# Conditioning columns of a hybrid decoder layer: 28 weight tiles go from VectorE to TensorE, and 16 KB per partition of SBUF from a copy of the conditions to two weight places

### What does this kernel compute?

```python
def _layer(x, c, ...):
    mod = (jax.nn.silu(c) @ w_ada + b_ada).reshape(bsz, N_MOD, 1, D_MODEL)
    sh1, sc1, gt1, sh2, sc2, gt2 = (mod[:, 0], ..., mod[:, 5])

    hn = _rmsnorm(x, g_norm1) * (1.0 + sc1) + sh1
    proj = hn @ w_in
    q, k, v, xl, gl = jnp.split(proj, [...], axis=-1)
    ...
    mix = jnp.concatenate([attn, lru], axis=-1) @ w_out
    x = x + gt1 * mix

    hn2 = _rmsnorm(x, g_norm2) * (1.0 + sc2) + sh2
    u = hn2 @ w_up
    uc, ffn_conv_new = _causal_dwconv(u, ffn_conv_prev, w_ffn_conv, b_ffn_conv)
    ug, uv = jnp.split(uc, 2, axis=-1)
    x = x + gt2 * ((jax.nn.gelu(ug) * uv) @ w_down)
```

### Which lines change?

Groups 13 to 19 become `ada` units like the others: their weights are laid out as for the others, the fills of `k0`, `v0`, `k1` and `v1` are three `ada` units each (before one or two of the three were `col` units), and the order of the groups in the fills becomes that of their numbers. VectorE's two reductions, the bias step, `c_all`, its load (2048 KB) and its ScalarE step are gone. Places 11 and 12 stay in the ring throughout. `shift2` and the 16 KB keep their own room.

```diff
-COLS = tuple(range(13, 20))
+COLS = ()
...
- 'k0': ('caa', 'caa', 'caa', 'caa'),
- 'v0': ('cca', 'cca', 'cca', 'cca'),
- 'k1': ('cca', 'cca', 'cca', 'cca'),
+ 'k0': ('aaa', 'aaa', 'aaa', 'aaa'),
+ 'v0': ('aaa', 'aaa', 'aaa', 'aaa'),
+ 'k1': ('aaa', 'aaa', 'aaa', 'aaa'),
...
- 'v1': ('cca', 'cca', 'cca', 'cca'),
+ 'v1': ('aaa', 'aaa', 'aaa', 'aaa'),
...
-OPENS = {11: INDEX["col", COLS[-1], MT - 1], 12: INDEX["col", COLS[-1], MT - 1],
-         **{6 + part: INDEX["v", 1, part] for part in range(KK)}}
+ALWAYS = FIXED + (11, 12)
+OPENS = {**{6 + part: INDEX["v", 1, part] for part in range(KK)}}
...
-UNTIL = {6: before_norm(0), 7: before_norm(4), 8: before_norm(8), 9: before_norm(12), 11: 30, 12: 30,
+UNTIL = {6: before_norm(0), 7: before_norm(4), 8: before_norm(8), 9: before_norm(12),
...
-        free = {s: had.get(s, -1) for s in FIXED}
+        free = {s: had.get(s, -1) for s in ALWAYS}
...
-        c_all = sb("c_all", [P, 2, KK, CW])
-        shift2 = tmp("shift2", [P, KT, QS])
-        temps.close()
-        junk = sb("junk", [P, 2 * KT * QS], mybir.dt.bfloat16)[:, 0:KK * CW]
+        sb("places_11_and_12", [P, 2 * KK * CW])
+        shift2 = sb("shift2", [P, KT, QS])
...
-                    if u == C_ALL_AT:
-                        used(sync, early_unit(11))
-                        used(sync, early_unit(12))
-                        sync.dma_start(c_all[:], c_all_d).then_inc(sem("c_all_loaded"), 16)
...
-                    dve.scalar_tensor_tensor(junk, flat(raw[SLOT[u]]), 1.0, flat(c_all[:, 0]), ALU.mult, ALU.mult,
-                                             accum_out=mod[:, MT * g + part, 0:1])
...
-                    dve.scalar_tensor_tensor(flat(w_lo[SLOT[u]]), flat(raw[SLOT[u]]), 1.0, flat(c_all[:, 1]), ALU.mult, ALU.mult,
-                                             accum_out=mod[:, MT * g + part, 1:2]).then_inc(sem("col_made"), 1)
```

More of the change, by code:

```diff
@@ L197, in unit @@
                 later(1, "a1", g - 4)
-        if kind in ("ada", "col") and g == 19 and part == MT - 1:
+        if kind == "ada" and g == 19 and part == MT - 1:
             later(MODS_AT, "mods")
-    rest = {"a": [(mod_kind(g), g, part) for g in range(8, 24) if g not in COLS for part in range(KT // KK)],
-            "c": [("col", g, part) for g in COLS for part in range(MT)]}
+    rest = {"a": [(mod_kind(g), g, part) for g in range(8, 24) if g not in COLS for part in range(KT // KK)], "c": []}
     def fill(kinds):
@@ L226, in norm_steps @@
             now("lru_setup")
-        if n == 35:
-            now("c_all")
     for k in range(KT):
@@ L465, in dout @@
         return nc.dram_tensor(name, shape, F32, kind="ExternalOutput").ap()
-    weights = {"ada": din("w_ada_t", [24 - len(COLS), 4, P, KK, CW]), "col": din("w_ada_cols", [len(COLS), MT, P, KK, CW]), "in": din("w_in_t", [10, 4, P, KK, CW]), "out": din("w_out_t", [4, 4, P, KK, CW]),
+    weights = {"ada": din("w_ada_t", [24 - len(COLS), 4, P, KK, CW]), "in": din("w_in_t", [10, 4, P, KK, CW]), "out": din("w_out_t", [4, 4, P, KK, CW]),
                "up": din("w_up_t", [2 * FG, 4, P, KK, CW]), "down": din("w_down_t", [4, FG, P, KK, CW])}
@@ L469, in build_program @@
     x_d, xo_d, c_d = din("x_t", [P, KT, T]), din("x_own_t", [P, KT, QS]), din("c_t", [P, KT, 2])
-    c_all_d = din("c_rows", [P, 2, KK, CW])
     vec_d, con_d, mask_d, fvec_d = din("vecs", [P, NV]), din("consts", [P, NCONST]), din("lru_masks", [P, SEQ + CORES]), din("ffn_vecs", [P, NF])
@@ L1065, in norm1 @@
                     act.activation(c8[:, 1, :], lam, ACT.Relu, scale=-1.0).then_inc(sem("c8_parts"), 1)
-                def conditions(_):
-                    act.wait_ge(sem("c_all_loaded"), 16)
-                    act.activation(c_all[:], c_all[:], ACT.Silu).then_inc(sem("c_all_ready"), 1)
                 def norm_in(k):
@@ L1267, in _ @@
                 each(act, high, unit_part,
-                     {"c_all": conditions, "xsq": x_squares, "norm1": norm1, "hnf": norm_in, "conv0": first_lru_tap, "gate_r": take_r,
+                     {"xsq": x_squares, "norm1": norm1, "hnf": norm_in, "conv0": first_lru_tap, "gate_r": take_r,
                       "gate_i": take_i, "root": root, "turn": turn, "ghi": lru_high, "qnorm": query_norm, "ksq": key_squares,
@@ L1286, in _ @@
                 dve.tensor_scalar(idx[:], pt[:], float(P), const("row", 1), ALU.mult, ALU.add).then_inc(sem("idx_ready"), 1)
[L1288 to L1295, removed]
-                    dve.scalar_tensor_tensor(junk, flat(raw[SLOT[u]]), 1.0, flat(c_all[:, 0]), ALU.mult, ALU.mult,
-                                             accum_out=mod[:, MT * g + part, 0:1])
-                def sample_col(u):
-                    kind, g, part = UNITS[u]
-                    dve.scalar_tensor_tensor(flat(w_lo[SLOT[u]]), flat(raw[SLOT[u]]), 1.0, flat(c_all[:, 1]), ALU.mult, ALU.mult,
-                                             accum_out=mod[:, MT * g + part, 1:2]).then_inc(sem("col_made"), 1)
[L1303 to L1314, removed]
                 def low(u):
@@ L1405, in value_rows @@
                     dve.sem_inc(sem("vs_ready"), 1)
[L1407 to L1410, removed]
                 def x_norm(k):
@@ L1618, in mods @@
                 def mods(_):
[L1620 to L1623, removed]
+                    e = ("turn", (mod_kind(19), 19))
+                    dve.wait_ge(short_taken(e), SHORT[e][3])
                     pairs, shift = a2s[:, :, 0:2], mod[:, 48:64, :]
@@ L1686, in _ @@
                       "oc": page_values, "ocs": page_sums, "znew": new_scores, "zns": new_cum, "cnew": new_args, "onew": new_values, "oslo": sample_low,
-                      "mods": mods, "x2acc": add_squares2, "x2pre": scale2, "h2": norm2, "hn2lo": norm2_low, "taps": taps, "glu": glu, "gatedlo": gated_low}, col_halves)
+                      "mods": mods, "x2acc": add_squares2, "x2pre": scale2, "h2": norm2, "hn2lo": norm2_low, "taps": taps, "glu": glu, "gatedlo": gated_low})
             @block.gpsimd
@@ L1784 @@
     shared = {
-        "w_ada_t": np.delete(units(a["w_ada"][0]), COLS, axis=0),
-        "w_ada_cols": np.ascontiguousarray(a["w_ada"][0].T.reshape(24, MT, P, KK, CW)[list(COLS)]),
+        "w_ada_t": units(a["w_ada"][0]),
         "w_in_t": units(a["w_in"][0]), "w_out_t": units(a["w_out"][0]),
@@ L1817 @@
             "c_t": feature_major(np.stack([a["c_prompt"][0], a["c_sample"][c]])),
-            "c_rows": np.ascontiguousarray(np.broadcast_to(np.stack([a["c_prompt"][0], a["c_sample"][c]]), (P, 2, D))).reshape(P, 2, KK, CW),
             "vecs": np.ascontiguousarray(np.concatenate(parts, axis=1)),
```

### Where does the old version spend its time?

One profiled execution on the slowest core, in us unless ns is written; L12 is line 12 of the kernel. 1 busy time (PEld: TensorE's weight loads), 2 busy tenths in 40 slices (PEclk: granted clock), 3 DMA queues, 4 the chain that ended last, 5 costly groups with the idle time before them and its releaser, 6 DMA issues.

```text
span 1106.3 us, 15301 instructions; the slowest of 8 cores (1091.5 to 1106.3 us)
## 1 busy us (share of the span) xinstructions
PE 1002.2 (91%) x4992; PEld 639.9 (58%) x4992; DVE 788.3 (71%) x926; ACT 613.2 (55%) x678; POOL 181.6 (16%) x114
## 2 busy tenths in 40 slices
PE   3789999769999799899899998999999999999998
PEld 2345665536666567675667665666666555555554
DVE  2045534348868776757668778999999888877776
ACT  2312123176565542136613666988898888766565
POOL 0000000000000012110110000576664444100000
PEclk9879999899999899989989998999999999999999
DMA  8999798697866448758689999999999999999994
GB/s 275 343 344 328 271 297 288 193 329 272 266 217 214 191 174 305 290 200 310 224 316 334 345 340 334 339 347 332 339 340 341 336 345 342 331 338 347 332 333 198
DMA packets 47581, 330.33 MB, mean 299 GB/s; under 512 B 5656, under 2 KB 5912, under 8 KB 8976
## 3 DMA queue, kind: packets, MB, share of 16 engines
q1 hardware_dynamic: 43488, 316.90, 83.7%
q0 software_dynamic: 3440, 11.61, 2.9%
q10 hardware_dynamic: 576, 0.84, 0.3%
HBM read 327.92 MB, written 1.41 MB: 298 GB/s over the span
## 4 chain that ended last, share of the span: by engine, by line
PE 55%; DMA 28%; DVE 7%; issue 4%; ACT 3%; SPq 1%; POOL 0%; DVEq 0%; ACTq 0%; POOLq 0%
PE ps L768 17%; PE ps L790 11%; DMA raw<-w_down_t 10%; PE ps L772 9%; PE ps L789 6%; DMA raw<-w_up_t 5%; DMA raw<-w_in_t 4%; PE ps L755 4%; DMA raw<-w_ada_t 3%; DVE w_lo L1324 3%; DMA page<-cache_k_t,idx 2%; DMA raw<-w_ada_cols 2%; ACT w_hi L1017 1%; PE ps L879 1%; PE ps L797 1%
## 5 line engine op out<-in xcount | busy, mean ns | idle before, releaser
L1324 DVE TENSOR_TENSOR w_lo<-raw,w_hi 128x2048 fp32r<-128x2048 f32 x200 | 455.6, 2289 | 88.9 <-ACT w_hi L1017 78.2
L1017 ACT ACTIVATE w_hi<-raw 128x2048 fp32r<-128x2048 f32 x200 | 382.0, 1913 | 176.7 <-DMA raw<-w_in_t 89.2
L768 PE MATMUL ps<-w_hi,hn 128*74 128x512 f32 x896 | 230.9, 400 | 11.5 <-ACT ev L1044 6.7
L768 PEld LDWEIGHTS ps<-w_hi,hn 128*74 128x74 f32 x896 | 127.3, 145 | 89.1 <-issue 18.8
L1747 POOL COPY upb<-fvec 128x8 f32<-128x8 f32 x24 | 120.1, 5010 | 114.6 <-DVE uc L1668 102.3
L772 PE MATMUL ps<-w_lo,hn 128*74 128x512 f32 x448 | 122.8, 396 | 6.0 <-DVE w_lo L1324 6.0
L790 PE MATMUL ps<-hn,w_hi 128*128 128x512 f32 x512 | 125.8, 401 | 0.6 <-ACT vtok L1033 0.6
L790 PEld LDWEIGHTS ps<-hn,w_hi 128*128 128x128 f32 x512 | 95.1, 189 | 36.1 <-issue 15.1
L1044 ACT ACTIVATE ev<-ps 74x512 f32<-74x512 f32 (+2 forms) x58 | 34.1, 588 | 124.1 <-PE ps L755 104.8
L768 PE MATMUL ps<-w_hi,gated 128*74 128x512 f32 x384 | 96.8, 394 | 0.4 <-ACT w_hi L1017 0.4
L772 PEld LDWEIGHTS ps<-w_lo,hn 128*74 128x74 f32 x448 | 63.2, 144 | 51.0 <-issue 15.8
(11 more groups left out here) (236 smaller groups left out, 949.4 us busy)
## 6 DMA issues: line engine op xcount, KB each, us to landing
raw<-w_up_t SPq DMA_DIRECT2D x96, 1024.0 KB, 22.4
raw<-w_ada_t SPq DMA_DIRECT2D x68, 1024.0 KB, 16.2
raw<-w_down_t SPq DMA_DIRECT2D x48, 1024.0 KB, 28.5
raw<-w_in_t SPq DMA_DIRECT2D x40, 1024.0 KB, 10.9
raw<-w_ada_cols SPq DMA_DIRECT2D x28, 1024.0 KB, 9.4
raw<-w_out_t SPq DMA_DIRECT2D x16, 1024.0 KB, 19.7
x<-x_t SPq DMA_DIRECT2D x4, 1040.0 KB, 14.5
c_all<-c_rows SPq DMA_DIRECT2D x1, 2048.0 KB, 18.9
```

Of the source, the lines that this page charges most:

```text
L768: pe.matmul(out, standing(kind, k, n), hi[:, j, :], start=begin and j == 0 and n == 0, stop=False)
L1017: act.activation(high_of(u)[:], raw[SLOT[u]][:], ACT.Copy).then_inc(sem("hi_made"), 1)
L1324: dve.tensor_tensor(w_lo[SLOT[u]][:], raw[SLOT[u]][:], high_of(u)[:], ALU.subtract).then_inc(sem("lo_made"), 1)
```

### What were the times without the change?

| | before |
|---|---|
| median of 3 runs | 1129.38 us (1114.38 to 1133.52) |
| profiled execution, own time | 1108.88 us |
| its span (slowest core) | 1106.3 us |
| PE busy | 1002.2 us, 91% |
| VectorE (DVE) busy | 788.3 us, 71% |
| ScalarE (ACT) busy | 613.2 us, 55% |
| moved by DMA | 330.33 MB, 299 GB/s in the mean |

### What was predicted before the run?

TensorE was taken to bound 250 to 620 us, and DMA the rest from 600 us. The terms 29 - 6 - 17 - 6 = 0 us, less 3 us for the dropped 2048 KB copy and steadier clock, gave 1126 us, range 1104 to 1146.

### What happened to the run time?

The edit cost 0.98% of the run time.

The kernel became about 1% slower. The changed kernel takes 1127.99 us in the median of 20 runs (from 1125.67 us), the kernel before 1118.18 us in 20 runs (from 1111.81 us); over the comparable runs the ratio is 1.0098 with a 95% interval of 1.0071 to 1.0125. Runs in which the cores of one die had a markedly lower granted clock are left out of every ratio, but not of the medians. The forecast was 1126 us, but against a time before of 1129.38 us, the median of three runs: it named a small gain, and there was a loss.

What follows compares the result with a forecast made beforehand.

Steps and rivals of the forecast that it cites:

- That the sum of TensorE's work decides: Between 250 and 620 us TensorE, busy 341 of 370 us, bounds the kernel; 28 moved units add 26 us.
- That the stage gives 17 us back: Between 250 and 620 us, late loads and low parts late behind VectorE's reductions go: 17 us saved, with the clock.
- That new groups cost 3 us for copy and transposes: On TensorE between 250 and 620 us, seven more groups to copy out and transpose add an estimated 3 us.
- That the places give 6 us ahead of the k units: Between 180 and 250 us, two units loaded ahead, each 3.1 us at 340 GB/s, save 6 us.
- That two more units loaded ahead take 6 us off the rest: At 610 us loads are two units further ahead, so the DMA-bound rest takes 6 us less.
- The other side as forecast: Middle idle time belongs to attention, page loads and ScalarE and stays: 1153 us, 2.1% slower; chance 0.13 for over 2% slower.

Runs made afterwards that it cites:

- whole groups: The changed kernel with the fills of k0, v0, k1 and v1 as four, four, four and no conditioning units: 1113.85 us, ratio 1.0013 to the kernel before.

### Why was the prediction wrong?

**The main cause.** The q, k, v and gl weights are multiplied between 250 and 620 us, and the change puts two costs on TensorE there. One is the matmul time of the 28 moved units (28.6 us more busy time in these matmuls, the strips). The other is a wait: the results of four units gather in one PSUM bank, ScalarE copies them out, and with three units to a fill a new group often begins right behind the last one, in the same bank. TensorE waited for that copy 8 times, 13.8 us in all. From the last matmul of q to the last of `w_out` the kernel took 30.2 us longer, and the 13.1 us that it had won ahead of that do not cover it. With the fills rearranged so that no group begins right behind another (which also moves the units and their loads), the ratio to the kernel before was 1.0013 instead of 1.0098, at 1113.85 us; with the groups split again it was 1.0075, at 1120.60 us, and TensorE again waited 12.7 us for the copy. So the wait is what turned an exchange without gain into a loss of 1%: about three quarters of that difference came back with it. Why one such wait reaches 5.16 us is seen on the two engines of the changed kernel. TensorE:

```profile
368.12 1.04 PE L745 MATMUL ps<-raw,c_act 128*2 128x512 f32 x8
374.32 3.59 PE L745 MATMUL ps<-raw,c_act 128*2 128x512 f32 x16 [5.16 <-ACT ev L1034]
```

and ScalarE in that time:

```profile
368.45 0.73 ACT L1094 ACTIVATE lru_a<-lru_r,c 128x524 f32<-128x524 f32 x1
369.27 0.64 ACT L1095 ACTIVATE lru_r<-lru_a 128x524 f32<-128x524 f32 x1
370.82 0.73 ACT L1101 ACTIVATE lru_m<-lru_m,least 128x524 f32<-128x524 f32 x1 [0.91 <-DVE lru_m L1422]
...
373.49 0.58 ACT L1034 ACTIVATE ev<-ps 98x512 f32<-98x512 f32 x1
```

The group's last unit ended at 369.2 us. The copy takes 0.58 us, but it stands in ScalarE's program behind work of the recurrent group, one step of which waits for VectorE, and of the keys' norm. The next group's strips begin only when it is done, and run at half the clock's rate at first (3.59 us for 16 where the chain before had 1.87; the granted clock between 374 and 378 us is the third number from the end, 0.50):

```profile
374.00:378.00 4.00, 3.68 (x20) 0.83 (x24) 0.43 (x1) 0.69 (x2) 0.00 (x0) 0.50 0.49 164
```

The Trainium skill, "Perfetto Trace Analysis", Matmuls, advises that independent groups of matmuls rotate through PSUM banks so that one's evacuation overlaps the next one's matmuls; the 13.8 us here agree, and so does their absence where a k or v part stands between two groups.

**That the sum of TensorE's work decides: wrong.** The prediction took TensorE as the bound because it was busy for 341 of 370 us, and charged 26 us for the moved units. The size is right, but the costs don't add. Out ended at 654.8 us before and at 671.9 us after the change. Without the bank waits it ended at 660.2 us, without the matmul time of the 28 units (TensorE multiplied 8 of their 512 columns, and the bank waits were 17.1 us) at 658.0 us, and without both at 657.0 us. Once one is gone, the other costs 1 to 3 us; together they cost 14.9. What else holds the stage is seen where the matmuls were cut and no group waited for its bank: TensorE idled for 10.9 us more in 250 us, waiting for the recurrent group and the attention's page loads, and the granted clock fell from 0.96 to 0.92, so that the rest of its work ran longer. High busy time was no proof of a bound here. It also grows when the clock is low: with VectorE's reductions cut short in the kernel before, its 4992 matmul records took 1016.5 us of busy time instead of 1002.2, at a clock of 0.943 instead of 0.962. The Trainium skill, "Perfetto Trace Analysis", Identifying the Most-Contended Engine, says that matmul busy time is not a good measure of how close TensorE is to its roofline. These traces are in line with that: cutting the strips' busy time from 92.3 to 69.8 us moved the end of out by 3.2 us.

**That the stage gives 17 us back: the step that failed in the sum.** The forecast charged 29 us to the stretch of the k, v and gl units and counted on 17 of them to come back, as VectorE's late low parts and late loads would vanish and the clock would rise. From the end of q to the end of out the kernel took 30.2 us longer, the whole of the added work, where the forecast had 12. TensorE's idle time there, by the means of the cores, was 25.2 us before and 27.8 us after: what other waits gave up, the wait for the copy took. Without it the idle time was 19.8 us. The clock gave an estimated 3 us (0.034 x 391.5 us before against 0.024 x 421.7 us after, at clocks of 0.966 and 0.976). VectorE was not what held the stage: with its 56 reductions cut to 64 of 2048 elements in the kernel before, the ratio was 0.9995 (0.9924 to 1.0066), and the four cores whose clock was not lower won 5 us there. The forecast itself had said that little of the reductions was on the path, and its sum forgot it.

**That new groups cost 3 us for copy and transposes: mis-sized.** The transposes of a group take TensorE 0.79 to 0.98 us in the chain after, 6 us for seven; and the wait for the copy, 13.8 us, was not in the sum at all. The kernel had it to read: `make_banks` gives bank 5 to every conditioning group from number 10 on.

**That the places give 6 us ahead of the k units: right in kind, too small.** q ended 13.1 us earlier, at 250.3 us. With the two places put back as before it ended at 260.5 us, so about 10 of the 13.1 us are the places (9.2 by the six cores whose clock was not lowered). The rest would be the copy of 2048 KB that is no longer loaded; this was not tried by itself.

**That two more units loaded ahead take 6 us off the rest: wrong.** The lead was real: when the last of the k and v units ended, 145 weight loads had been issued, where it had been 143. But from there on the ring has the same number of places in both kernels, and when out ended, 162 had been issued in both. A load can't be issued before a place is free, and so the DMA engines stood at 74% and 248 GB/s between 650 and 700 us, around the second norm, where they had been at 100% and 339 GB/s. From the end of out the later stages took 445.4 us against 439.7; no lead showed in the time.

**The other side as forecast** had the idle time of the middle belong to other chains and not shrink. Its 29 us less 6 are 23 us, which makes 1152 us and 2.0% (the forecast wrote 1153 and 2.1%). The idle time did not shrink, and out ended 17.1 us later; that it was less than 23 is the early gain, which was twice as large. Of the idle time, though, half was a wait that this side had not named either, the 13.8 us for the copy.

**The number.** That 1126 us lies 2 us from the measured 1127.99 us is luck: the time that it started from, 1129.38 us, was 11 us above the median of the 20 runs, about as much as the change cost.

**What stays open.** Without either cost, the stretch from the end of q to the end of out still took 17.4 us longer than before: out ended at 657.0 us, 2.2 us after the kernel before, with 15.2 us of early gain spent. The seven more groups' transposes are 6 us of that, 6.5 us are more idle time (31.7 us against 25.2), and the lower clock (0.950 against 0.966) is an estimated 7 us, part of it in the idle time. So the early gain is spent even without the strips' matmuls. Which chain of the recurrent group or the attention makes the idle time was not tried, and neither was another bank for every second group, the direct test of the bank wait.

### What carries over to other kernels?

When work moves to the engine that looks busiest, count the banks it uses as well as its time: units that fill one PSUM bank in groups should not follow each other directly where the copy out queues behind other work, and here fills of four, four, four and no units instead of three each were worth 9 to 14 us. Test whether an engine bounds a stage by cutting its work: here 22 us less on an engine at 92% bought 3 us. Read such a cut core by core, with the clock beside it. More places in a ring pay where the ring is the limit, and a lead is lost at the next point where it is full.

### What did the runs show of the hardware that was not expected?

TensorE's clock took back a part of what was saved on TensorE. With whole groups and 28 units cut to 8 of 512 columns, the granted clock from the end of q to the end of out was 0.950 in the mean of the cores against 0.974 without the cut, and TensorE idled there for 31.7 us against 19.8. The strips behind the 5.16 us wait took 3.59 us for 16 records where 16 elsewhere took 1.87, at a granted clock of 0.50, the lower of its two levels, 1.2 and 2.4 GHz. The Trainium skill, "TensorE: Matmul & The Clock Gate", Part 1, says that low is the default and activity lifts it; the lower clock behind more idle time agrees. So the 22 us of matmuls that filled gaps of TensorE were almost free here.
